# Log decays of the scan fetched by DMA for two heads at a time, clamped in place, with VectorE products over two heads per operation

## The chip, the cores and the metric

The kernel runs on one core of one Trainium2 chip. The metric is the device time of one execution in microseconds; the time before is 2823.64 us, the median of three runs (2823.5 to 2824.4).

## The reference, cut to what matters

A step of a two-layer model over 128 context tokens and 128 latent tokens (s = 0 and s = 1). Each layer projects the normalized tokens with `w_in`, and has an attention branch and a scan branch, which are merged and projected again. The scan branch has 64 heads of width 64 in 8 groups of 8 heads, runs forward and backward (d = 0 and 1), and has one chunk of 128 tokens:

```
acs        = cumsum(dt * a)                       # per head and token; from the end for d = 1
decay_in   = exp(acs[i] - acs[j]) where j <= i    # 128 x 128 for each head, d and s
y_diag     = (C B^T * decay_in) @ (x * dt)
y_off      = C @ start_state * exp(acs)
new state  = B^T @ (x * dt * exp(acs_last - acs))
```

All is float32. The kernel computes large products as three float32r products of high and low parts (hi*hi, hi*lo, lo*hi), and small ones as plain float32.

## The kernel before, in words

Five engine programs are written out by hand and run in order; semaphores join them. All weights stream through one pattern, the half step: SyncE loads 512 KB into one of five `raw` slots (L646), ScalarE writes the high part `w_h` (`hi_half`, L442), VectorE the low part `w_l` (`lo_half`, L449), and TensorE does the products (`mm_half`, L455): first those of the high part (L479 and L480, or L474 and L475), then, behind a wait for `lo_ready`, those of the low part (L490 or L486). `w_h` and `w_l` have four places, so ScalarE and VectorE can be at most some halves ahead of TensorE.

Everything else is hung behind half steps by number. `ssd_steps(q)` of each engine is a table from the number of a half to the work that the engine does right after its own part of that half. So work queued at step k on an engine stands ahead of that engine's part of half k + 1. During the 16 halves of a group's projections (8 channel-major ones of 24 products with 256 columns, 8 token-major ones of 12 products with 512 columns) the scan of the group before is done. There are 16 such stretches, 8 in each of two layers.

The scan of one group before the change, with q the group and h its head:

- TensorE step h: `decay` (L886, product at L898) waits for `exp_done`, and copies the cumulated log decays of head h over 128 partitions of an accumulator bank: 512 columns, a selecting column `sel` against `H`, which holds the high and low parts of the log decays of 64 heads.
- TensorE step 1: `y_start` (L902); step 2: `xt_T` (L911), 8 transposes of x, done with L750; step 4: `y_T(q - 1)` (L928), 8 transposes; step 4 + h: `y_diag(q, h)` (L919), 4 products at L753, behind `M_ready`; step 7: `banks_back`, a wait for `yT_read`; step 11: `final_states` (L941).
- ScalarE step 2 + h: `exp(q, h)` (L1255): four Relu of 128 x 128 that read the bank and clamp (L1263), and one Exp of 128 x 512 (L1267), into one of four buffers `E`. Step 3, behind `exp(q, 1)`: `xt_evac` (L1249, done at L1253), which waits for `xt_T`. Step 6: `y_hi(q - 1)`; step 13: `stores`.
- VectorE step 3 + h: `M(q, h)` (L1718): a product with dt (128 x 512), one with the masked C B^T (128 x 512) and a sum of the two directions (128 x 256); all VectorE tensor-tensor operations outside the halves have the line L1494, that of the helper `tt`. Step 2: `masked`; step 3, behind `M(q, 0)`: `y_off`; step 6, behind `M(q, 3)`: `y_lo(q - 1)` (L1759, done at L1763), which ends with `yT_read`; steps 11 and 12: `conv_1`, `conv_2` (L1538); step 14: `add_y`.
- GpSimd, in order: `xw` (L2044, two products of 128 x 512) as soon as `xt_evac` is done; `y` times the skip weight (L2050, two products) as soon as `y_T(q - 1)` is done; then DMAs of the states.

Before the groups, `log_decays` (L855) computes `H` with products at L866 in two copies, ScalarE and VectorE split it in `H_hi` and `H_lo`.

The lines that set the order around the change:

```
st = {0: [], 1: [lambda: y_start(q)], 2: [lambda: xt_T(q)], 11: [lambda: final_states(q)]}     # TensorE
st = {1: [lambda: z_silu(q)], 3: [lambda: xt_evac(q)], 13: [lambda: stores(q)]}                # ScalarE
    st[2 + h] = [lambda h=h: exp(q, h)] + st.get(2 + h, [])
st = {3: [lambda: y_off(q)], 14: [lambda: add_y(q)]}                                           # VectorE
    st[3 + h] = [lambda h=h: M(q, h)] + st.get(3 + h, [])
```

Of the kernel before, what the change touches and what calls it, by code (L numbers as in the profile page):

```python
# [17 lines left out]
ALU = mybir.AluOpType  # L18
# [14 lines left out]
HG = NH // NG  # L33
D_STATE = 128
# [36 lines left out]
K_ID, K_U, K_L, K_COS, K_SIN, K_MOD, K_SEL, K_WIDTH = 0, 128, 256, 384, 512, 640, 648, 712  # L71
# [120 lines left out]
def constants():  # L192
# [17 lines left out]
    for h in range(NH):  # L210
        k[h, K_SEL + h] = 1.0
        k[NH + h, K_SEL + h] = 1.0
# [51 lines left out]
def build(nc, a, o):  # L264
    with ExitStack() as ctx:
# [7 lines left out]
        x_dram = nc.dram_tensor("x_scratch", (2, TOK, D_MODEL), F32).ap()  # L273
        gate_dram = nc.dram_tensor("gate_scratch", (2, D_MODEL), F32).ap()
# [30 lines left out]
        E = [part(512).rearrange("p (d s n) -> p d s n", d=2, s=2) for _ in range(2)]  # L305
# [4 lines left out]
        E += [part(512).rearrange("p (d s n) -> p d s n", d=2, s=2) for _ in range(2)]  # L310
# [35 lines left out]
        sel32 = part(NH, 4864)  # L346
# [3 lines left out]
        cst = sb("cst", [P, K_SEL])  # L350
        ident, Umat, Lmat = cst[:, K_ID:K_ID + P], cst[:, K_U:K_U + P], cst[:, K_L:K_L + P]
        one = cst[0:P, K_U + P - 1:K_U + P]
        sel = sb("sel", [P, NH], F32R)
# [8 lines left out]
        H = sb("H", [P, 2, 2, P], F32R)  # L362
# [275 lines left out]
        def _(sp):  # L638
# [52 lines left out]
            sp.dma_start(cst[:], a["cst"][:, 0:K_SEL]).then_inc(s_("const_loaded"), DMA)  # L691
# [41 lines left out]
        def _(pe):  # L733
# [30 lines left out]
            def layer(L, more):  # L764
# [90 lines left out]
                def log_decays():  # L855
# [3 lines left out]
                    pe.wait_ge(s_("const_cast"), 1)  # L859
# [26 lines left out]
                def decay(q, h):  # L886

                    if h == 0:
                        pe.wait_ge(s_("H_ready"), L + 1)
                        if q == 0:  # L890
                            pe.wait_ge(s_("cb_even"), L * 4 + 4)
                            pe.wait_ge(s_("cb_odd"), L * 4 + 4)
                        else:
                            pe.wait_ge(s_("st_stored"), L * NG + q)
                    if h >= 2:
                        pe.wait_ge(s_("exp_done"), (L * NG + q) * HG + h - 1)
                    b = A[:, 2 + h % 2, :]
                    mm = pe.matmul(b, sel[:, q * HG + h:q * HG + h + 1].to_broadcast([P, P]), H[:].rearrange("p d s n -> p (d s n)"),  # L898
                                   start=True, stop=True, skip_group_check=True)
                    mm.then_inc(s_("decay_done"), 1)  # L900

                def y_start(q):  # L902

                    pe.wait_ge(s_("st_loaded"), (L * NG + q + 1) * DMA)
                    if q:
# [13 lines left out]
                def y_diag(q, h):  # L919
# [3 lines left out]
                    pe.wait_ge(s_("M_ready"), (L * NG + q) * HG + h + 1)  # L923
                    for s in range(2):
                        mm = fp32(A[:, s, h * HP:(h + 1) * HP], E[h % 4][:, 0, s, :], xt[:, s, h * HP:(h + 1) * HP], h == 0)
# [15 lines left out]
                def final_states(q):  # L941
                    pe.wait_ge(s_("exp_done"), (L * NG + q) * HG + HG)
# [164 lines left out]
        def _(act):  # L1107
# [38 lines left out]
            def layer(L, more):  # L1146
# [49 lines left out]
                def H_hi():  # L1196
                    act.wait_ge(s_("acsT_done"), L + 1)
                    act.activation(H[:].rearrange("p d s n -> p (d s n)"), A[:, 0, :], F.Copy).then_inc(s_("H_hi"), 1)

                def decays():  # L1200
# [7 lines left out]
                      38: [H_hi], 39: [lambda: bc_silu(2)]}  # L1208
                if L == 0:
# [7 lines left out]
                    act.wait_ge(s_("masks_loaded"), DMA)  # L1217
                    act.activation(sel[:], sel32, F.Copy).then_inc(s_("const_cast"), 1)
# [36 lines left out]
                def exp(q, h):  # L1255
                    G = L * NG + q
                    act.wait_ge(s_("decay_done"), G * HG + h + 1)
                    if h >= 4:
                        act.wait_ge(s_("y_part"), G * HG + h - 3)
                    e = E[h % 4]  # L1260
                    for d in range(2):
                        for s in range(2):
                            ins = act.activation(e[:, d, s, :], A[:, 2 + h % 2, (2 * d + s) * P:(2 * d + s + 1) * P],  # L1263
                                                 F.Relu, scale=-1.0, bias=SA[:, 2 * d + s, q * HG + h:q * HG + h + 1])
                    ch.link(ins)
                    ch.wait()
                    act.activation(e, e, F.Exp, scale=-1.0).then_inc(s_("exp_done"), 1)  # L1267
# [14 lines left out]
                def squares(q):  # L1282
                    act.wait_ge(s_("yz_ready"), L * NG + q + 1)
                    for s in range(2):
                        if s:
                            ch.wait()
                        ch.link(act.activation(E[0].rearrange("p d s n -> p (d s n)"), y[:, s], F.Square, accum_out=ss[:, s:s + 1]))
# [873 lines left out]
```

## Time and profile before

| | |
|---|---|
| median of three runs | 2823.64 us (2823.5 to 2824.4) |
| span of the profiled execution | 2823.8 us |
| TensorE busy | 2765.8 us, 98% |
| TensorE weight loads | 2352.6 us, 83% |
| VectorE busy | 1962.2 us, 69% |
| ScalarE busy | 1482.7 us, 53% |
| GpSimd busy | 186.6 us, 7% |
| DMA | 594.16 MB, mean 210 GB/s |
| granted TensorE clock, mean | 0.994 of full speed |

The span runs from the first to the last instruction of the profiled execution; the measured times of the runs lie within 0.8 us of it, so nothing of size lies around it. Matmuls are pipelined: the time that one takes of the engine is the distance from its start to the next one's start, not its duration. A share of busy time is a mean over stages with different limits.

### The profile page before, as it was taken

What the parts mean: (1) busy time and instruction counts of PE and PEld (TensorE: products, weight loads), DVE (VectorE), ACT (ScalarE), POOL (GpSimd) and SP (SyncE); (2) the same over time, 40 slices, a digit from 0 to 9 for tenths busy, and PEclk for the clock granted to TensorE, in tenths of its full rate; (3) what the DMA queues carried; (4) which work ended last, traced back from release to release, by engine and by line L of the source; (5) the groups of instructions that cost most, each with busy time, mean ns of one, the idle gap of its engine ahead of it and who ended that gap; (6) DMA issues with size and microseconds to landing.
All of it is one profiled execution on the core that took longest, in us unless ns stands there. A gap on an engine that the chain in (4) does not pass through costs nothing.

```text
span 2823.8 us, 40297 instructions
## 1 busy us (share of the span) xinstructions
PE 2765.8 (98%) x16160; PEld 2352.6 (83%) x16160; DVE 1962.2 (69%) x2434; ACT 1482.7 (53%) x2210; POOL 186.6 (7%) x243
## 2 busy tenths in 40 slices
PE   7999999999999999999999999999999999999998
PEld 4898898888777898877779888888888888897886
DVE  2488888887887445588875788988966644545554
ACT  3356777676333445534334577677744434545443
POOL 0000121111000000000010011111110000000000
PEclk8999999999999999999999999999999999999999
DMA  9944545556887554587895545554466665454664
GB/s 393 338 167 162 171 160 172 173 171 211 317 304 257 201 165 149 165 305 287 324 308 175 179 151 171 171 179 159 164 228 234 249 202 171 160 172 165 208 216 164
DMA packets 166330, 594.16 MB, mean 210 GB/s; under 512 B 19988, under 2 KB 22292, under 8 KB 165760
## 3 DMA queue, kind: packets, MB, share of 16 engines
q1 hardware_dynamic: 155376, 558.24, 56.5%
q0 software_dynamic: 10704, 33.34, 3.9%
q8 instruction: 127, 2.08, 0.3%
q14 instruction: 59, 0.48, 0.1%
q10 hardware_dynamic: 64, 0.02, 0.0%
HBM read 577.85 MB, written 13.66 MB: 209 GB/s over the span
## 4 chain that ended last, share of the span: by engine, by line
PE 89%; DVE 6%; DMA 2%; ACT 1%; issue 1%; SPq 0%; DVEq 0%; POOLq 0%; POOL 0%; ACTq 0%
PE PM L474 19%; PE PM L486 19%; PE PM L475 19%; PE PM L479 7%; PE PM L490 7%; PE PM L480 7%; PE A L753 5%; DMA Zt<-in_w_mod 2%; DVE w_l L452 2%; DVE X L1538 1%; DVE arena L1494 1%; PE PM L750 1%; PE A L750 1%; PE A L898 1%; PE A L505 1%
## 5 line engine op out<-in xcount | busy, mean ns | idle before, releaser
L452 DVE TENSOR_TENSOR w_l<-raw,w_h 128x1024 fp32r<-128x1024 f32 (+1 forms) x880 | 1052.0, 1210 | 726.3 <-ACT w_h L447 719.3
L447 ACT ACTIVATE w_h<-raw 128x1024 fp32r<-128x1024 f32 (+1 forms) x880 | 902.5, 1046 | 733.7 <-PE PM L486 518.9
L474 PE MATMUL PM<-w_h,hT_h 128*128 128x512 f32 x1408 | 562.6, 400 | 2.1 <-issue 1.6
L475 PE MATMUL PM<-w_h,hT_l 128*128 128x512 f32 x1408 | 549.7, 390 | 0.0
L479 PE MATMUL PM<-hT_h,w_h 128*128 128x256 f32 x1920 | 487.5, 292 | 5.1 <-ACT w_h L447 2.6
L480 PE MATMUL PM<-hT_l,w_h 128*128 128x256 f32 x1920 | 470.9, 283 | 0.0
L474 PE MATMUL PM<-w_h,Z 128*128 128x512 f32 x1024 | 403.4, 394 | 3.9 <-DVE arena L1494 2.8
L475 PE MATMUL PM<-w_h,Z 128*128 128x512 f32 x1024 | 399.2, 390 | 0.0
L479 PEld LDWEIGHTS PM<-hT_h,w_h 128*128 128x128 f32 x1920 | 367.4, 191 | 20.1 <-issue 11.4
L486 PE MATMUL PM<-w_l,hT_h 128*128 128x512 f32 x1408 | 377.4, 390 | 0.5 <-DVE w_l L452 0.5
L480 PEld LDWEIGHTS PM<-hT_l,w_h 128*128 128x128 f32 x1920 | 368.2, 192 | 6.2 <-issue 4.8
L474 PEld LDWEIGHTS PM<-w_h,hT_h 128*128 128x128 f32 x1408 | 264.8, 188 | 59.6 <-issue 7.3
L486 PEld LDWEIGHTS PM<-w_l,hT_h 128*128 128x128 f32 x1408 | 264.2, 188 | 57.8 <-DVE w_l L452 1.3
L475 PEld LDWEIGHTS PM<-w_h,hT_l 128*128 128x128 f32 x1408 | 264.8, 188 | 52.1 <-issue 0.5
L486 PE MATMUL PM<-w_l,Z 128*128 128x512 f32 x1024 | 274.2, 390 | 1.2 <-DVE w_l L452 1.2
L490 PE MATMUL PM<-hT_h,w_l 128*128 128x256 f32 x1920 | 270.1, 283 | 4.5 <-DVE w_l L452 4.3
L490 PEld LDWEIGHTS PM<-hT_h,w_l 128*128 128x128 f32 x1920 | 247.9, 192 | 6.2 <-DVE w_l L452 6.2
L474 PEld LDWEIGHTS PM<-w_h,Z 128*128 128x128 f32 x1024 | 192.3, 188 | 54.6 <-issue 11.0
L486 PEld LDWEIGHTS PM<-w_l,Z 128*128 128x128 f32 x1024 | 192.1, 188 | 42.3 <-DVE w_l L452 2.0
L475 PEld LDWEIGHTS PM<-w_h,Z 128*128 128x128 f32 x1024 | 192.3, 188 | 38.9
L1494 DVE TENSOR_TENSOR arena<-arena 128x512 f32<-128x512 f32 (+1 forms) x286 | 184.4, 645 | 9.8
L1263 ACT ACTIVATE arena<-A,SA 128x128 f32<-128x128 f32 x512 | 145.5, 370 | 35.7 <-PE A L753 22.7
(205 smaller groups left out, 2322.9 us busy)
## 6 DMA issues: line engine op xcount, KB each, us to landing
raw<-in_w_in SPq DMA_DIRECT2D x608, 512.0 KB, 3.8
raw<-in_w_ps SPq DMA_DIRECT2D x128, 512.0 KB, 4.6
Zt<-in_w_mod SPq DMA_DIRECT2D x96, 512.0 KB, 13.4
arena<-in_w_mod SPq DMA_DIRECT2D x80, 512.0 KB, 6.3
raw<-in_w_pa SPq DMA_DIRECT2D x64, 512.0 KB, 4.0
raw<-in_w_out SPq DMA_DIRECT2D x64, 512.0 KB, 5.6
arena<-in_states POOLq DMA_DIRECT2D x16, 512.0 KB, 3.7
out_states_out<-arena POOLq DMA_DIRECT2D x16, 512.0 KB, 2.9
```

The source lines that it names most:

```text
L447: act.activation(w_h[:, k % RING, :, 0:n], half_raw(k, n), ACT.Copy).then_inc(hi_ready, 1)
L452: dve.tensor_tensor(w_l[:, k % RING, :, 0:n], half_raw(k, n), w_h[:, k % RING, :, 0:n].bitcast(F32), ALU.subtract).then_inc(lo_ready, 1)
L474: pe.matmul(tok_out(s), hi[:, kt, tk], wh, start=kt == 0, stop=False, skip_group_check=True)
L475: pe.matmul(tok_out(s), lo[:, kt, tk], wh, start=False, stop=False, skip_group_check=True)
L479: pe.matmul(ch_out(t), wh[:, cs], hi[:, kt], start=kt == 0 and t % 2 == 0, stop=False, skip_group_check=True)
L480: pe.matmul(ch_out(t), wh[:, cs], lo[:, kt], start=False, stop=False, skip_group_check=True)
L486: mm = pe.matmul(tok_out(s), hi[:, kt, s * TOK:(s + 1) * TOK], wl, start=False, stop=kt == last_kt, skip_group_check=True)
L490: mm = pe.matmul(ch_out(t), wl[:, t * P:(t + 1) * P], hi[:, kt], start=False, stop=kt == last_kt, skip_group_check=True)
L750: return pe.transpose(out, in_, ident[0:in_.shape[0], 0:in_.shape[0]])
L753: return pe.matmul(out, lhsT, rhs, start=start, stop=stop, skip_group_check=True)
L1263: ins = act.activation(e[:, d, s, :], A[:, 2 + h % 2, (2 * d + s) * P:(2 * d + s + 1) * P], F.Relu, scale=-1.0, bias=SA[:, 2 * d + s, q * ...
L1494: return dve.tensor_tensor(out, a_, b_, op)
```

## The change

TensorE no longer copies the log decays over the partitions. `H` becomes one plain copy of 64 x 512, which ScalarE stores to a scratch tensor in device memory (`H_store`). For each pair of heads ScalarE's queue issues a DMA (`fetch`) that copies the pair's 1024 values over all 128 partitions into one of two buffers `decay_rows` (512 KB each, 32 for each layer). `clamp` does the four Relu of a head in that buffer; one Exp of 128 x 1024 for the pair writes `E`, which now has two buffers of a pair each. VectorE's `M` works on pairs, with operations of 128 x 1024, 128 x 1024 and 128 x 512.

The places move: on ScalarE, `clamp` for a pair's first head is at step 2 + 2p, for its second at 3 + 2p, followed by the Exp; `fetch` for the pair after next is at step 4 + 2p. On VectorE `M` of pair p is at step 4 + 2p. On TensorE both `y_diag` of pair p are at step 5 + 2p, `final_states` is at step 8 (from 11), and `stores` on ScalarE at 12 (from 13). The diff, cut to its core:

```diff
-                def decay(q, h):
...
-                    mm = pe.matmul(b, sel[:, q * HG + h:q * HG + h + 1].to_broadcast([P, P]), H[:].rearrange("p d s n -> p (d s n)"),
-                                   start=True, stop=True, skip_group_check=True)
...
-                    st = {0: [], 1: [lambda: y_start(q)], 2: [lambda: xt_T(q)], 11: [lambda: final_states(q)]}
+                    st = {1: [lambda: y_start(q)], 2: [lambda: xt_T(q)], 8: [lambda: final_states(q)]}
...
-                        st[h] = [lambda h=h: decay(q, h)] + st.get(h, [])
-                        st[4 + h] = st.get(4 + h, []) + [lambda h=h: y_diag(q, h)]
+                        at = 5 + h // 2 * 2
+                        st[at] = st.get(at, []) + [lambda h=h: y_diag(q, h)]
...
-                        for w in range(2):
-                            mm = fp32(A[NH * w:NH * w + NH, 0, ds * P:(ds + 1) * P], SA[:, 8 + ds, :], (Umat, Lmat)[ds // 2], ds == 0)
+                        mm = fp32(A[0:NH, 0, ds * P:(ds + 1) * P], SA[:, 8 + ds, :], (Umat, Lmat)[ds // 2], ds == 0)
...
+                def H_store():
+                    act.wait_ge(s_("H_ready"), L + 1)
+                    act.dma_start(acs_dram[L], H[:]).then_inc(s_("H_stored"), DMA)
+
+                def fetch(n):
+
+                    if n < NG * PAIRS:
+                        if n < 2:
+                            act.wait_ge(s_("H_stored"), (L + 1) * DMA)
+                        else:
+                            act.wait_ge(s_("exp_done"), L * NG * PAIRS + n - 1)
+                        rows_of = acs_dram[L, 2 * n:2 * n + 2].rearrange("h n -> (h n)")
+                        act.dma_start(decay_rows[n % 2], rows_of.unsqueeze(0).to_broadcast([P, 1024]))\
+                            .then_inc(s_(f"decays_loaded{n % 2}"), DMA)
...
+                def clamp(q, h):
...
+                    if h % 2 == 0:
+                        act.wait_ge(s_(f"decays_loaded{p % 2}"), (L * NG * PAIRS // 2 + n // 2 + 1) * DMA)
+                    for ds in range(4):
+                        ins = act.activation(rows_of[:, ds], rows_of[:, ds], F.Relu, scale=-1.0, bias=SA[:, ds, q * HG + h:q * HG + h + 1])
+                    ch.link(ins)
...
+                    if p >= 2:
+                        act.wait_ge(s_("y_part"), G * HG + 2 * p - 2)
                     ch.wait()
-                    act.activation(e, e, F.Exp, scale=-1.0).then_inc(s_("exp_done"), 1)
+                    act.activation(E[p % 2].rearrange("p h d s n -> p (h d s n)"), decay_rows[p % 2], F.Exp, scale=-1.0)\
+                        .then_inc(s_("exp_done"), 1)
...
+                    st = {1: [lambda: z_silu(q)], 3: [lambda: xt_evac(q)], 12: [lambda: stores(q)]}
+                    for p in range(PAIRS):
+                        at = 2 + 2 * p
+                        st[at] = [lambda p=p: clamp(q, 2 * p)] + st.get(at, [])
+                        st[at + 1] = [lambda p=p: clamp(q, 2 * p + 1), lambda p=p: exp(q, p)] + st.get(at + 1, [])
+                    for p in range(PAIRS):
+                        st[4 + 2 * p] = [lambda p=p: fetch(q * PAIRS + p + 2)] + st.get(4 + 2 * p, [])
...
+                    ev = E[p % 2].rearrange("p h d s n -> p h (d s) n")
+                    ch.link(tt(ev, ev, SA[:, 4:8, h:h + 2].rearrange("p q h -> p h q").unsqueeze(3).to_broadcast([P, 2, 4, P]), ALU.mult))
                     ch.wait()
+                    eh = E[p % 2].rearrange("p h d s n -> p h (d s n)")
+                    ch.link(tt(eh, eh, BCX[:, q:q + 2, :].rearrange("p d n -> p (d n)").unsqueeze(1).to_broadcast([P, 2, 4 * P]), ALU.mult))
                     ch.wait()
+                    ed = E[p % 2].rearrange("p h d s n -> p h d (s n)")
+                    tt(ed[:, :, 0], ed[:, :, 0], ed[:, :, 1], ALU.add).then_inc(s_("M_ready"), 1)
...
-                    for h in range(HG):
-                        st[3 + h] = [lambda h=h: M(q, h)] + st.get(3 + h, [])
+                    for p in range(PAIRS):
+                        st[4 + 2 * p] = [lambda p=p: M(q, p)] + st.get(4 + 2 * p, [])
```

`sel`, its load and its cast go away, and so does `H_lo`. `fetch(0)` and `fetch(1)` of a layer are issued by ScalarE at step 9 of the layer's first group stretch.

## Rows read from the trace of the kernel before

**Rows 1.** The page: span, and busy time of each engine

```profile
span 2823.8 us, 40297 instructions
PE 2765.8 (98%) x16160; PEld 2352.6 (83%) x16160; DVE 1962.2 (69%) x2434; ACT 1482.7 (53%) x2210; POOL 186.6 (7%) x243
```

**Rows 2.** Windows: length, busy PE PEld DVE ACT POOL, clock, DMA share, GB/s; sum of 16

```profile
345.20:400.90 55.70, 55.67 (x354) 49.11 (x353) 48.89 (x71) 40.52 (x75) 7.98 (x8) 1.00 0.50 170
...
sum 890.40, PE 888.87 PEld 774.68 DVE 771.41 ACT 642.14 POOL 131.70; mean PE 55.55 PEld 48.42 DVE 48.21 ACT 40.13 POOL 8.23
```

**Rows 3.** Groups by line and shape: TensorE products that the change removes or halves

```profile
L898 PE MATMUL A<-H,sel 128*128 128x512 f32 x128 | 50.1, 391 | 0.0
...
L753 PE MATMUL A<-cst,SA 128*64 128x128 f32 x32 | 2.2, 279 | 0.0
```

**Rows 4.** Timeline of TensorE, 345 to 401 us: start, length, line, count

```profile
353.09 0.39 PE L898 MATMUL A<-H,sel 128*128 128x512 f32 x1
353.32 1.03 PE L750 MATMUL PM<-cst,X 128*128 128x128 f32 x8
...
361.26 0.56 PE L753 MATMUL A<-X,arena 128*128 128x64 f32 x4
361.62 0.37 PE L479 MATMUL PM<-hT_h,w_h 128*128 128x256 f32 x1
...
363.61 1.12 PE L490 MATMUL PM<-hT_h,w_l 128*128 128x256 f32 x8
...
370.71 1.12 PE L490 MATMUL PM<-hT_h,w_l 128*128 128x256 f32 x8
...
372.25 0.48 PE L474 MATMUL PM<-w_h,hT_h 128*128 128x512 f32 x1
```

**Rows 5.** Timeline of ScalarE, the same stretch

```profile
354.39 1.02 ACT L1253 ACTIVATE X<-PM 128x1024 f32<-128x1024 f32 x1 [3.05 <-PE PM L750]
355.31 1.05 ACT L447 ACTIVATE w_h<-raw 128x1024 fp32r<-128x1024 f32 x1
```

**Rows 6.** Timeline of VectorE, the same stretch

```profile
350.82 0.68 DVE L1494 TENSOR_TENSOR arena<-arena,SA 128x512 f32<-128x512 f32 x1
...
356.40 1.42 DVE L452 TENSOR_TENSOR w_l<-raw,w_h 128x1024 fp32r<-128x1024 f32 x1 [1.78 <-ACT w_h L447]
357.74 1.53 DVE L1494 TENSOR_TENSOR arena<-arena,SA 128x512 f32<-128x512 f32 x1
...
361.51 0.68 DVE L1494 TENSOR_TENSOR arena<-arena,SA 128x512 f32<-128x512 f32 x1
362.23 2.60 DVE L1494 TENSOR_TENSOR arena<-arena 128x512 f32<-128x512 f32 x2
...
366.60 1.15 DVE L1494 TENSOR_TENSOR arena<-arena 128x512 f32<-128x512 f32 x2
367.67 1.65 DVE L1763 SCALAR_TENSOR_TENSOR Z<-PM,chw,Z 128x256 fp32r<-128x256 f32 x4
369.24 1.22 DVE L452 TENSOR_TENSOR w_l<-raw,w_h 128x1024 fp32r<-128x1024 f32 x1
```

**Rows 7.** Timeline of GpSimd, the same stretch

```profile
355.69 3.03 POOL L2044 TENSOR_TENSOR arena<-X,SA 128x512 f32<-128x512 f32 x2 [13.30 <-ACT X L1253]
361.60 2.94 POOL L2050 TENSOR_TENSOR X<-X,SA 128x512 f32<-128x512 f32 x2 [2.88 <-PE PM L750]
```

**Rows 8.** Groups by line and shape: a VectorE operation of 1024 elements

```profile
L1494 DVE TENSOR_TENSOR X<-X 128x1024 f32<-128x1024 f32 x16 | 19.6, 1225 | 0.5
```

**Rows 9.** Groups by line and shape: ScalarE's clamp and Exp

```profile
L1263 ACT ACTIVATE arena<-A,SA 128x128 f32<-128x128 f32 x512 | 145.5, 370 | 35.7 <-PE A L753 22.7 <-PE A L898 12.8
L1267 ACT ACTIVATE arena<-arena 128x512 f32<-128x512 f32 x128 | 81.0, 633 | 3.7
```

**Rows 10.** DMA issues: engine, count, KB each, median us to landing

```profile
arena<-in_states POOLq DMA_DIRECT2D x16, 512.0 KB, 3.7
...
arena<-in_final_norm_g POOLq DMA_DIRECT2D x1, 1024.0 KB, 5.6
```

More of the change, by code:

```diff
@@ L33 @@
 HG = NH // NG
+PAIRS = HG // 2
 D_STATE = 128
@@ L304, in build @@
         BC = BCX[:, 1:17]
-        E = [part(512).rearrange("p (d s n) -> p d s n", d=2, s=2) for _ in range(2)]
+        E = [part(1024).rearrange("p (h d s n) -> p h d s n", h=2, d=2, s=2)]
         xw = part(1024).rearrange("p (d n) -> p d n", d=2)
@@ L309, in build @@
         yo_b = part(512)
-        E += [part(512).rearrange("p (d s n) -> p d s n", d=2, s=2) for _ in range(2)]
+        E += [part(1024).rearrange("p (h d s n) -> p h d s n", h=2, d=2, s=2)]
+        decay_rows = [Zt[:, 7, :], Zt[:, 15, :]]
         def CB(q):
@@ L345, in build @@
         fng = part(2048, 5376)
[L346 removed]
         modg = part(512, 0).rearrange("p (t n) -> p t n", t=2)
         gbias = part(512).rearrange("p (t n) -> p t n", t=2)
[L350 removed]
+        cst = sb("cst", [P, K_WIDTH])
         ident, Umat, Lmat = cst[:, K_ID:K_ID + P], cst[:, K_U:K_U + P], cst[:, K_L:K_L + P]
         one = cst[0:P, K_U + P - 1:K_U + P]
[L353 removed]
         cond = sb("cond", [P, KT, 32])
@@ L689, in chunk @@
                     half(L, c, i, w, block)
-            sp.dma_start(cst[:], a["cst"][:, 0:K_SEL]).then_inc(s_("const_loaded"), DMA)
+            sp.dma_start(cst[:], a["cst"]).then_inc(s_("const_loaded"), DMA)
             for m in range(KT):
@@ L922, in y_diag @@
                         pe.wait_ge(s_("xt_ready"), L * NG + q + 1)
-                    pe.wait_ge(s_("M_ready"), (L * NG + q) * HG + h + 1)
+                    pe.wait_ge(s_("M_ready"), (L * NG + q) * PAIRS + h // 2 + 1)
                     for s in range(2):
-                        mm = fp32(A[:, s, h * HP:(h + 1) * HP], E[h % 4][:, 0, s, :], xt[:, s, h * HP:(h + 1) * HP], h == 0)
+                        mm = fp32(A[:, s, h * HP:(h + 1) * HP], E[h // 2 % 2][:, h % 2, 0, s, :], xt[:, s, h * HP:(h + 1) * HP], h == 0)
                     mm.then_inc(s_("y_part"), 1)
@@ L1253, in xt_evac, with exp @@
                     act.activation(xt[:], PM[:, 2:4, :], F.Copy).then_inc(s_("xt_ready"), 1)
-                def exp(q, h):
-                    G = L * NG + q
[L1257 to L1265, printed above, removed]
+                def clamp(q, h):
+                    p = h // 2
+                    n = q * PAIRS + p
+                    rows_of = decay_rows[p % 2].rearrange("p (h q n) -> p h q n", h=2, q=4)[:, h % 2]
+                    if h % 2 == 0:
[3 more added lines that the diff above has]
+                    ch.link(ins)
+                def exp(q, p):
+                    G = L * NG + q
+                    if p >= 2:
+                        act.wait_ge(s_("y_part"), G * HG + 2 * p - 2)
                     ch.wait()
-                    act.activation(e, e, F.Exp, scale=-1.0).then_inc(s_("exp_done"), 1)
+                    act.activation(E[p % 2].rearrange("p h d s n -> p (h d s n)"), decay_rows[p % 2], F.Exp, scale=-1.0)\
+                        .then_inc(s_("exp_done"), 1)
                 def y_hi(q):
@@ L1326, in ssd_body @@
                     ch.reset()
-                ssd_body(0, {0: [decays], 3: [lambda: center(3)], 5: [lambda: bc_silu(3), lambda: end_phase(act)], 8: [lambda: cb_odd(1)], 10: [lambda: cb_odd(3)],
+                ssd_body(0, {0: [decays], 3: [lambda: center(3)], 5: [lambda: bc_silu(3), lambda: end_phase(act)], 8: [lambda: cb_odd(1)], 9: [lambda: fetch(0), lambda: fetch(1)], 10: [lambda: cb_odd(3)],
                              12: [lambda: cb_odd(5)], 14: [lambda: cb_odd(7)]})
@@ L1991, in _ @@
                 pool.dma_start(x2[:, s], v).then_inc(s_("x_loaded"), DMA)
-            pool.dma_start(sel32, a["cst"][:, K_SEL:K_WIDTH]).then_inc(s_("masks_loaded"), DMA)
             wait_alone(pool, s_("half_exp_set"), 1)
```

57 lines of the change are left out of this document (17 added, 40 removed).

## The prediction

> **What bounds the kernel now.** I read the page first: TensorE is busy 98% of the span, VectorE 69%, ScalarE 53% [rows 1]. A share over nine stages says little, so the second view is the table of windows over the 16 stretches in which the scan runs. There TensorE is busy 55.67 of 55.70 us at the full granted clock, VectorE 48.9 and ScalarE 40.5 [rows 2]; all 16 together are 890 us, and the other stretches hold nothing that the change touches but the log decays. So TensorE sets the pace, and a product taken from it is worth its whole slot, as long as VectorE follows. Whether it follows is not told by 48.9 of 55.7 but by where that work stands, and for this I laid the timelines of the engines beside each other for one stretch, 345 to 401 us [rows 4 to 7]; the middle stretches repeat it within 0.1 us.
>
> What the reader is to see there: VectorE waits 1.78 us for the high part of half 4, and from 356.40 on it has work without a break. ScalarE makes that high part at 355.31, right behind `xt_evac`, which waited until TensorE had done the transposes of x (354.39) [rows 5, 6]. TensorE needs the low part of half 7 at 370.71; VectorE has it at 369.24 + 1.22 = 370.46 [rows 4, 6]. So the second engine is 0.25 us behind the first at that place, in a stretch where the mean leaves it 6.8 us.
>
> **The change part by part.** All times are in the one profiled execution, whose span of 2823.8 us is the median of the runs (2823.64) to 0.2 us.
>
> *Products taken from TensorE.* The copy at 353.09 is followed by the next product at 353.32: 0.23 us each [rows 4], eight a group, 1.84 us, and 128 in all [rows 3], 29.4 us. In `log_decays` 16 of 32 products go, of 2.2 us together [rows 3]; the two copies go to different columns and may run beside each other, so between 0 and 1.1 us; I take 0.5.
>
> *The place of VectorE's products.* This is the step that decides. Before, the product block of head 0 runs at 350.82, ahead of the wait for half 4 [rows 6]. After, the first block is the pair's at step 4, behind that wait, where the path is tight: from the wait to the low part of half 7 VectorE had three heads to do, now it has four. I work the chain out on the same clock, with TensorE's end of half 0 held where it is.
>
> 1. Three copies stand ahead of the x transposes, so these end 0.69 us earlier: `xt_evac` begins at 353.70, the high part of half 4 at 354.62, its low part at 355.71, and GpSimd's `xw` products run from 355.00 to 358.03 (before 355.69 to 358.72) [rows 5 to 7].
> 2. The first product of the block begins at 357.05. Before, its like began at 357.74 and took 1.53 instead of 0.68 us [rows 6]: it got going when GpSimd ended, at 358.72. Now GpSimd ends at 358.03, and 1024 elements take 1.225 us [rows 8] less the start-up of some 0.14 (the 512 took 0.55 of their 0.68 after 358.72), so it ends at 359.1.
> 3. Second product 359.15 to 360.37; the sum, 512 elements, 360.4 to 361.1. Low parts take 1.22, and an operation that needs nothing of the one ahead starts 0.08 before its end (367.67 + 1.65 against 369.24) [rows 6]: half 5 to 362.25, half 6 to 363.4. Second block 3.15 us to 366.45, `y_lo` 1.65 to 368.0, low part of half 7 to 369.25.
> 4. On top comes GpSimd's second pair of products, which starts after `y_T`. Five copies are gone ahead of it (1.15 us): 360.45 instead of 361.60, and now it meets the low parts of halves 5 and 6. Before, it made two operations of VectorE take 2.60 us, where the same two alone take 1.15 [rows 6]: 1.45 longer. Held once by each product, at 0.85 as in step 2 less the little that its own start covers, it is some 1.65. I take 1.55. The low part of half 7 is there at 370.8.
> 5. TensorE, with seven copies gone (1.61) and one `y_diag` moved behind half 7 (361.26 to 361.62, 0.36), would want it at 370.71 - 1.97 = 368.74 [rows 4]. It waits 2.1 us in all; about half of it falls at half 5, whose low part is wanted at 363.61 - 1.51 = 362.10 and comes at 363.1.
> 6. From there: half 7's second part at 370.85, 0.95 long, then two `y_diag` of 0.36: half 8 at 372.52, before 372.25 [rows 4]. From half 8 on both kernels have the same products (four `y_diag`, `final_states`), and VectorE has less to do.
>
> So a group gains 1.84 and waits 2.1: 0.27 us longer. The first and last group of a layer have other neighbours (no `y_T`, or other projections); I take them as the rest. 16 x 0.27 = 4.3, less 0.5: plus 3.8 us.
>
> *Cheaper VectorE operations.* A pair costs 2 x 1.225 + 0.68 instead of 2 x (0.68 + 1.15) = 3.66: 0.5 us less, 34 us over 64 pairs. It is in the chain above for two pairs; for the others TensorE is the later engine, and it is worth nothing. No row has an operation with this access pattern (two heads, four rows, a repeated column): from 1.225, the row of the plain one, to 1.37, twice the smaller one [rows 6, 8]; at 1.37 the two blocks add 0.6 to the chain. I take 1.225, nearest in shape.
>
> *ScalarE.* Four Relu took 145.5 / 128 = 1.14 us a head, and Exp 0.63 [rows 9]. From `decay_rows` no such Relu is in the trace: between 0.28 and the 0.37 of one alone, 1.14 to 1.48 a head; the Exp of 1024 between 1.05 (the high part, same width [rows 5]) and 1.27. What hides it: behind the high part of half 4 (355.6) ScalarE has two clamps, a high part and the Exp of the second pair, 1.14 + 0.95 + 1.14 + 1.05, done at 359.9 and wanted by VectorE's second block at 363.3 + 1.55 = 364.9; then a high part to 360.8, the clamp of head 4, and `y_hi`, taken as long as `y_lo` (1.65), to 363.6, while `y_lo` starts at 366.45 + 1.55 = 368.0. Without this cover of 4.4 us each us would be one of the path.
>
> *DMA.* 64 copies of 512 KB are 33.5 MB, some 38 GB/s on 170 in these stretches, with the DMA engines half busy [rows 2]. A load of this size lands after 3.7 us, and a copy of one row over all partitions, twice as big, after 5.6 [rows 10]. Issued at 355.6 it is waited for at 360.8, after 5.2 us: cost 0, from either row. `fetch` waits for an Exp that ScalarE itself has ended a high part earlier; behind it in the queue stands only the next clamp. What the issue itself takes of ScalarE's queue no row shows; up to 1 us a copy it has the same cover, and I take 0.
>
> *Removed waits.* ScalarE waits 35.7 us in all at its clamp [rows 9], all of it slack of an engine that is ahead: nothing.
>
> **A rule against it.** The row shows an operation of VectorE that ends 0.55 us after GpSimd's end, whatever its overlap [rows 6, 7]. The Trainium skill, "SBUF — State Buffer", section "Who interferes with whom", says the same in general: a VectorE instruction with two SBUF inputs and a GpSimd one that reads SBUF exclude each other for the whole instruction. The trace agrees (1.53 us for 0.68). If the two only slowed each other, the delays of 0.85 and 1.55 us in steps 2 and 4 would be about half, 1.2 us less a group, and the sum 2808.
>
> **Rivals.**
> 1. *The whole slot is gained*: VectorE or ScalarE turn out far enough ahead. For it: the 6.8 us that VectorE has left in a stretch. Against: half 7, where it has 0.25. 2823.8 - 29.9 = 2794.
> 2. *GpSimd holds VectorE less*, one hold of 0.85 fewer because its second pair falls elsewhere: 0.27 - 0.85 = -0.58 a group, 2823.8 - 9.3 - 0.5 = 2814. For: its start at 360.45 is within 0.05 us of the start of VectorE's sum, so a little decides what it meets. Against: either order there gives nearly the same end of the chain.
> 3. *The fetch comes late* (the other side). Place: clamp of head 4, then `y_hi`, then `y_lo`. It decides from 9.6 us to landing: the 5.2 to its wait, and the cover of 4.4. Each us beyond adds 16. At 11 us: 3.8 + 22, 2850. For: the copies share engines with weight loads. Against: 3.7 and 5.6 us.
> 4. *The paired operations cost as two*, +0.6 a group: 2837; a restart of TensorE after each wait would come to the same size.
>
> **How the numbers follow.** Forecast 0.60, at 2828, alone 2820 to 2836; rivals 0.08, 0.12, 0.10, 0.10. From 2811 to 2841 leaves out rival 1 and most of rival 3. What a measurement tells from no change is 0.2%, 5.6 us. Faster by that: rival 1, most of rival 2, a little of the forecast: 0.19. Slower: rivals 3 and 4, and the third of the forecast that lies above 2829.2: 0.42. Within: 0.39.
>
> **What would show it.** The group's period 55.8 to 56.4 us in the windows; TensorE waiting for `w_l` at L490 about 1 us at half 5 and 1 us at half 7 of each group, none such before; VectorE idle longer ahead of half 4; fetches landing under 6 us; ScalarE not waiting for them. Wrong it would be if the period fell to 54, if the wait were at another engine's tile (`decay_rows`, `M_ready`), or if VectorE's operations of 1024 were not 1.2 us.

## The result, and the profile after

The changed kernel takes 2834.95 us (median of five runs, 2833.84 to 2838.75), the kernel before 2824.40 beside it (2823.50 to 2825.32): ratio 1.0037, 95% interval 1.0025 to 1.0048. It is slower by more than the 0.2% that can be told from no change. The forecast was 2828 with a range of 2811 to 2841: the direction and the place are those of the prediction, the size, plus 10.5 us, is more than twice its plus 3.8.

The page of the changed kernel: its span, busy times, and the shares of the chain that ended last. The profiled execution took 2834.36 us.

```profile
span 2832.5 us, 39767 instructions
...
PE 2745.4 (97%) x16016; PEld 2335.2 (82%) x16016; DVE 1942.0 (69%) x2240; ACT 1485.2 (52%) x2145; POOL 194.8 (7%) x242
...
PE 81%; DVE 12%; DMA 2%; issue 2%; ACT 2%; SPq 0%; ACTq 0%; DVEq 0%; POOLq 0%; POOL 0%
```

TensorE is 20 us less busy than before [rows 1], and the span is 8.7 us longer: the products that went were replaced by waits, and by more than they had been.

The window of a middle stretch, from TensorE's end of half 0 to the next (columns as in [rows 2]):

```profile
345.85:401.91 56.06, 54.21 (x347) 47.95 (x346) 47.80 (x59) 40.66 (x72) 8.56 (x8) 1.00 0.63 206
```

A group takes 56.06 us where it took 55.77 (from one `xt_evac` to the next, 354.39 to 410.14 and on), so 0.29 more, at the full granted clock, and TensorE stands still for 1.85 us in it. TensorE's waits by tile, over the whole span (total, times, longest, us):

```profile
PE PM L488 <- DVE w_l L450: 31.2, 32, 2.3
...
PE PM L484 <- DVE w_l L450: 5.5, 5, 2.0
```

L488 and L484 are the low-part products that were L490 and L486: the waits are for VectorE's low parts, none for `decay_rows`, the fetches or `M_ready`. In the stretch that the prediction worked out they stand so (start, length; in brackets the idle time before and what ended it):

```profile
363.82 1.22 PE L488 MATMUL PM<-hT_h,w_l 128*128 128x256 f32 x8 [0.95 <-DVE w_l L450]
...
371.63 1.21 PE L488 MATMUL PM<-hT_h,w_l 128*128 128x256 f32 x8 [0.91 <-DVE w_l L450]
...
373.49 0.47 PE L472 MATMUL PM<-w_h,hT_h 128*128 128x512 f32 x1
```

They are at half 5 and half 7, and half 8 begins at 373.49. VectorE in the same stretch:

```profile
356.38 1.43 DVE L450 TENSOR_TENSOR w_l<-raw,w_h 128x1024 fp32r<-128x1024 f32 x1 [3.74 <-ACT w_h L445]
357.73 2.06 DVE L1500 TENSOR_TENSOR arena<-arena,SA 128x1024 f32<-128x1024 f32 x1
359.83 1.95 DVE L1500 TENSOR_TENSOR arena<-arena 128x1024 f32<-128x1024 f32 x2
361.69 4.05 DVE L450 TENSOR_TENSOR w_l<-raw,w_h 128x1024 fp32r<-128x1024 f32 x2
365.67 1.21 DVE L1500 TENSOR_TENSOR arena<-arena,SA 128x1024 f32<-128x1024 f32 x1
366.92 1.95 DVE L1500 TENSOR_TENSOR arena<-arena 128x1024 f32<-128x1024 f32 x2
368.79 1.65 DVE L1766 SCALAR_TENSOR_TENSOR Z<-PM,chw,Z 128x256 fp32r<-128x256 f32 x4
370.36 2.35 DVE L450 TENSOR_TENSOR w_l<-raw,w_h 128x1024 fp32r<-128x1024 f32 x2
```

The reader is to see one line at the top and then no gap: VectorE idles 3.74 us ahead of half 4 (1.78 before, [rows 6]), because `M` of the first pair now stands behind that wait, and is then busy without a break up to the low part of half 7. GpSimd in that stretch:

```profile
355.68 3.03 POOL L2046 TENSOR_TENSOR arena<-X,SA 128x512 f32<-128x512 f32 x2 [13.48 <-ACT X L1250]
361.15 3.52 POOL L2052 TENSOR_TENSOR X<-X,SA 128x512 f32<-128x512 f32 x2 [2.44 <-PE PM L748]
```

Its first pair of products ends at 358.71 and VectorE's first product, 1.22 us by itself, at 359.79; its second pair lies over the low parts of halves 5 and 6, which take 4.05 us for two, where two such low parts take 2.35 behind `y_lo` (370.36).

The groups by shape of ScalarE's clamp and Exp (busy, mean ns, idle before), and the fetches (count, KB each, median us to landing):

```profile
L1260 ACT ACTIVATE Zt<-Zt,SA 128x128 f32<-128x128 f32 x512 | 162.1, 390 | 0.0
L1268 ACT ACTIVATE arena<-Zt 128x1024 f32<-128x1024 f32 x64 | 67.9, 1060 | 36.8 <-PE A L751 35.0
```

```profile
Zt<-acs_scratch ACTq DMA_DIRECT2D x64, 512.0 KB, 3.9
```

The fetch lands after 3.9 us and the clamp never waits for it. That far the profile is the forecast. What the forecast had no term for is behind two of the longest waits, in the last group of layer 0 and of layer 1; the windows of 2 us around them (643 to 651, 2039 to 2045) have the granted clock as the third number from the end:

```profile
644.95 2.08 PE L484 MATMUL PM<-w_l,hT_h 128*128 128x512 f32 x4 [2.01 <-DVE w_l L450]
...
2041.72 1.20 PE L484 MATMUL PM<-w_l,hT_h 128*128 128x512 f32 x4 [2.01 <-DVE w_l L450]
```

```profile
643.00:645.00 2.00, 0.05 (x1) 0.05 (x1) 2.00 (x2) 2.00 (x6) 0.81 (x1) 0.98 0.34 119
645.00:647.00 2.00, 2.00 (x6) 1.63 (x6) 2.00 (x2) 1.81 (x5) 0.00 (x0) 0.50 0.52 154
647.00:649.00 2.00, 2.00 (x11) 1.90 (x10) 1.93 (x3) 0.34 (x1) 0.00 (x0) 0.50 0.74 268
649.00:651.00 2.00, 2.00 (x6) 1.61 (x5) 2.00 (x6) 2.00 (x4) 0.00 (x0) 0.50 0.27 107
...
2039.00:2041.00 2.00, 0.70 (x4) 0.23 (x2) 2.00 (x2) 2.00 (x7) 1.58 (x2) 1.00 0.73 242
2041.00:2043.00 2.00, 1.28 (x7) 1.11 (x8) 2.00 (x3) 2.00 (x6) 0.00 (x0) 1.00 0.24 39
2043.00:2045.00 2.00, 2.00 (x13) 1.77 (x13) 1.97 (x2) 1.79 (x4) 0.00 (x0) 1.00 0.92 285
```

TensorE waited 2.01 us for a low part at both places. After the first wait the granted clock is 0.50, the 1.2 GHz level, for some 6.8 us; after the second it stays at 1.00. Before, no window of the scans shows less than 0.9.

Laid against the trace of before, product by product, the 8.7 us are: 5.35 in the eight scan stretches of layer 0, 2.83 in those of layer 1, 0.63 between the layers, about -0.1 elsewhere. The two layers do the same work, so about 2.5 us of the first is that one stretch at the lower clock, and most of the 0.63 is another (windows at 1460 to 1464), behind a wait of 2.47 us that both kernels have. The medians differ by 10.5, and that is the same difference seen on other runs. The time of a run lies some 1.8 us above its span (2834.36 above 2832.5 in the profiled run). So the span of 2823.8 belongs to a run of about 2825.6 us (an estimate), 1.2 above the median of before, and the profiled run of the changed kernel lies 0.6 below its own median: 8.7 + 1.2 + 0.6 is 10.5. The prediction and the part ahead of it take the span for the median of the runs; that the two nearly agree is chance.

### The profile page after: what moved, and what is told of

It reads as the page before. It is cut to its first block, busy times and chain, and to the rows that moved or that the text cites. A ratio compares the mean times of both kernels' runs of the same rounds, so it can differ in the third digit from the quotient of the medians.

```text
span 2832.5 us, 39767 instructions
## 1 busy us (share of the span) xinstructions
PE 2745.4 (97%) x16016; PEld 2335.2 (82%) x16016; DVE 1942.0 (69%) x2240; ACT 1485.2 (52%) x2145; POOL 194.8 (7%) x242
## 3 DMA queue, kind: packets, MB, share of 16 engines
q8 instruction: 126, 2.06, 0.3%
## 4 chain that ended last, share of the span: by engine, by line
PE 81%; DVE 12%; DMA 2%; issue 2%; ACT 2%; SPq 0%; ACTq 0%; DVEq 0%; POOLq 0%; POOL 0%
PE PM L472 19%; PE PM L484 19%; PE PM L473 19%; PE PM L488 6%; PE PM L477 5%; PE PM L478 5%; PE A L751 5%; DVE arena L1500 5%; DVE w_l L450 4%; DVE X L1544 2%; DMA Zt<-in_w_mod 2%; PE A L748 1%; ACT w_h L445 1%; PE A L503 1%; PE PM L748 1%
## 5 line engine op out<-in xcount | busy, mean ns | idle before, releaser
L450 DVE TENSOR_TENSOR w_l<-raw,w_h 128x1024 fp32r<-128x1024 f32 (+1 forms) x880 | 1071.0, 1235 | 722.1 <-ACT w_h L445 715.0
L484 PE MATMUL PM<-w_l,hT_h 128*128 128x512 f32 x1408 | 378.5, 391 | 4.3 <-DVE w_l L450 4.3
L484 PEld LDWEIGHTS PM<-w_l,hT_h 128*128 128x128 f32 x1408 | 264.7, 188 | 62.2 <-DVE w_l L450 5.6
L488 PE MATMUL PM<-hT_h,w_l 128*128 128x256 f32 x1920 | 272.6, 285 | 31.2 <-DVE w_l L450 31.2
L488 PEld LDWEIGHTS PM<-hT_h,w_l 128*128 128x128 f32 x1920 | 247.2, 192 | 37.7 <-DVE w_l L450 37.7
L484 PE MATMUL PM<-w_l,Z 128*128 128x512 f32 x1024 | 274.1, 389 | 1.2 <-DVE w_l L450 1.2
L484 PEld LDWEIGHTS PM<-w_l,Z 128*128 128x128 f32 x1024 | 192.0, 188 | 42.3 <-DVE w_l L450 2.1
L1260 ACT ACTIVATE Zt<-Zt,SA 128x128 f32<-128x128 f32 x512 | 162.1, 390 | 0.0
L1500 DVE TENSOR_TENSOR arena<-arena 128x512 f32<-128x512 f32 (+2 forms) x158 | 146.7, 929 | 5.4
```

What stands on the lines that cost most here:

```text
L450: dve.tensor_tensor(w_l[:, k % RING, :, 0:n], half_raw(k, n), w_h[:, k % RING, :, 0:n].bitcast(F32), ALU.subtract).then_inc(lo_ready, 1)
L484: mm = pe.matmul(tok_out(s), hi[:, kt, s * TOK:(s + 1) * TOK], wl, start=False, stop=kt == last_kt, skip_group_check=True)
L488: mm = pe.matmul(ch_out(t), wl[:, t * P:(t + 1) * P], hi[:, kt], start=False, stop=kt == last_kt, skip_group_check=True)
L1260: ins = act.activation(rows_of[:, ds], rows_of[:, ds], F.Relu, scale=-1.0, bias=SA[:, ds, q * HG + h:q * HG + h + 1])
L1500: return dve.tensor_tensor(out, a_, b_, op)
```

## The experiments

My theory: VectorE's chain from its wait for half 4 to the low part of half 7 sets the stretch, by its place and by GpSimd's hold on it. The rivals were the fetch, the price of the paired operations and, later, another cause of the lower clock. All edits are to the changed kernel. The "period" is the time from one `xt_evac` to the next in the middle groups: 55.77 us before, 56.06 after.

**The first pair of blocks ahead of the wait.**

```diff
-                    for p in range(PAIRS):
+                    st[3] = st[3] + [lambda: M(q, 0)]
+                    for p in range(1, PAIRS):
                         st[4 + 2 * p] = [lambda p=p: M(q, p)] + st.get(4 + 2 * p, [])
```

> Theory: the path runs through VectorE, from its wait for the high part of half 4 to the low part of half 7, and it became too long because the product block of the first pair stands behind that wait. The block of pair 0 is put at step 3, behind y_off, where VectorE idles 3.7 us. Then no low part is late: the period of a middle group falls from 56.06 to 53.9 to 54.2 us (55.77 less eight copies of 0.23), TensorE's waits for w_l fall from 37 us in all to under 8, and the time is 2792 to 2804. Rival, the fetches or their traffic hold the scan back: the block waits for the same fetch as now, so at most the 4 us of the slow-clock stretch go, 2825 to 2837. Rival, the two-head operations cost too much: VectorE's work is the same, so it comes due elsewhere, 2815 to 2837.

2802.08 us (2801.82 to 2803.15), ratio to before 0.9919 (0.9904 to 0.9934): the time is in the theory's range, and faster than both kernels. The period of 54.44 is 0.2 above its range, and TensorE still waits 13.0 us for low parts (10.2 at L488, 2.8 at L484), where under 8 were expected. Moving one operation group by one step gives 33 us, 31 of them in the scans; some 2.5 of these are the stretch at the lower clock, which this profile does not have in its scans. VectorE's timeline shows where the group went:

```profile
347.56 1.23 DVE L1500 TENSOR_TENSOR arena<-arena,SA 128x1024 f32<-128x1024 f32 x1
348.82 1.95 DVE L1500 TENSOR_TENSOR arena<-arena 128x1024 f32<-128x1024 f32 x2
351.19 1.57 DVE L450 TENSOR_TENSOR w_l<-raw,w_h 128x1024 fp32r<-128x1024 f32 x1 [0.42 <-ACT w_h L445]
...
358.00 2.06 DVE L1500 TENSOR_TENSOR arena<-arena,SA 128x1024 f32<-128x1024 f32 x1
```

The pair fills the idle time ahead of half 4, of which 0.42 us are left. The second pair's first product is still held (2.06 for 1.22), and in the middle groups TensorE waits at half 7 alone, 0.48 us.

**GpSimd's second pair of products later.**

```diff
                     ins.then_inc(s_("xw_ready"), 1)
+                    wait_alone(pool, s_("y_part"), G * HG + 4)
                     if q:
```

> GpSimd's product of x with the skip weight (two operations) waits until TensorE has done four heads of the group, so it no longer falls on the low parts of halves 5 and 6. Theory, with the two engines shutting each other out: 1.6 us go from VectorE's path, TensorE's wait falls from 2.1 to about 0.6 a group, period 54.4 to 54.9, time 2803 to 2814. If they only slowed each other by half: 0.8 us a group, 2818 to 2824. If VectorE's path does not set the pace (fetch, clock): 2830 to 2837.

2814.63 us (2813.26 to 2815.86), ratio 0.9963 (0.9950 to 0.9976), period 55.22. The time is 0.6 us above what exclusion gave and 3.4 below the lower end of half slowing, and the period is 0.3 above exclusion's 54.4 to 54.9. By itself it lies where half slowing would put it; where the time went decides. TensorE reaches the low parts of halves 5 and 7 0.85 us earlier each, 1.70 together, which is exclusion's 1.6, and its waits at L488 fall from 31.2 to 6.5 us. But 0.7 us of that come back at the first half of the next stretch, where it now waits for ScalarE's high part, and 0.1 at a low part ahead of it:

```profile
393.77 0.36 PE L477 MATMUL PM<-hT_h,w_h 128*128 128x256 f32 x1 [0.43 <-ACT w_h L445]
```

The 20 us between the two times also hold the 2.5 us that the lower clock cost in the scans of the changed kernel.

**Both edits together.**

> The changed kernel with both single edits together: the first pair of blocks is built behind y_off (ahead of VectorE's wait for the rounded weights of half 4), and GpSimd starts its D term only when the group's products of y are done. In the kernel with the first edit alone (2802.08 us) TensorE still waited 10.2 us in 18 places for w_l at half 7, about 0.48 in each middle group, and there the second pair's first product is held by GpSimd's D term (1404 ns mean of the first products against 1217 of an undisturbed one). Theory (what is left is GpSimd's hold on VectorE): these waits go, a few tenths come back on ScalarE as in the second edit alone (TensorE waited 6.7 us for w_h there against 2.6): 2792 to 2798 us. Rival A (VectorE's chain is short of half 7 even without the hold): 2800 to 2804, waits of about 0.5 stay. Rival B (the D term, late, holds the second pair's later product, lo7 or the final sum instead): 2803 to 2810.

2795.77 us (2794.90 to 2797.28), ratio 0.9895 (0.9880 to 0.9910), period 54.11: the theory's number. A middle stretch, and VectorE and GpSimd in it:

```profile
342.00:396.11 54.11, 53.94 (x346) 47.77 (x345) 47.38 (x59) 40.54 (x72) 8.23 (x8) 1.00 0.61 213
```

```profile
356.16 1.22 DVE L1500 TENSOR_TENSOR arena<-arena,SA 128x1024 f32<-128x1024 f32 x1
357.41 1.95 DVE L1500 TENSOR_TENSOR arena<-arena 128x1024 f32<-128x1024 f32 x2
```

```profile
364.90 3.05 POOL L2054 TENSOR_TENSOR X<-X,SA 128x512 f32<-128x512 f32 x2 [12.74 <-PE A L751]
```

GpSimd starts at 364.90, and the product that took 2.06 us takes 1.22. TensorE is busy for 53.94 of 54.11 us, and a middle group is 1.66 us shorter than before: nearly the whole slot of the copies, 1.84, is gained. This is rival 1 of the prediction (2794), had by other means than it said.

**The fetches a step later, behind the Exp.**

```diff
-                        st[4 + 2 * p] = [lambda p=p: fetch(q * PAIRS + p + 2)] + st.get(4 + 2 * p, [])
+                        st[5 + 2 * p] = st.get(5 + 2 * p, []) + [lambda p=p: fetch(q * PAIRS + p + 2)]
```

> Each fetch is issued behind the Exp of step 5 + 2p instead of ahead of the clamp of step 4 + 2p, some 5 us later; nothing else changes. Theory: ScalarE waits about 3 us for the third pair's data, under a cover of 4.4 us before y_lo wants y_hi, so the time stays within 5 us of the changed kernel, 2832 to 2841. Rival, the fetch is on the path already: each us of delay is one of the group, 16 x 3 us more, 2870 to 2890.

2850.21 us (2847.49 to 2855.81), ratio 1.0095 (1.0078 to 1.0112), period 56.5 to 58.2: between theory and rival, a miss for both. ScalarE's waits in this kernel (total, times, longest), and one stretch of its timeline:

```profile
ACT Zt L1260 <- DMA Zt<-acs_scratch: 74.4, 32, 3.4
```

```profile
366.28 1.28 ACT L1260 ACTIVATE Zt<-Zt,SA 128x128 f32<-128x128 f32 x4 [2.13 <-DMA Zt<-acs_scratch]
...
375.70 1.28 ACT L1260 ACTIVATE Zt<-Zt,SA 128x128 f32<-128x128 f32 x4 [2.48 <-DMA Zt<-acs_scratch]
```

Two clamps a group wait 2 to 3.4 us. At halves 5 and 7 TensorE waits as in the changed kernel, 0.95 and 0.9: there the cover of 4.4 us holds. But ScalarE falls behind by these waits, and its high parts come late where the prediction did not look: TensorE then waits 0.70 us for a low part at 338.25 and 0.41 us for a high part at 345.35, in the token-major halves and at the first half of the next stretch:

```profile
338.25 1.21 PE L484 MATMUL PM<-w_l,hT_h 128*128 128x512 f32 x4 [0.70 <-DVE w_l L450]
345.35 0.36 PE L477 MATMUL PM<-hT_h,w_h 128*128 128x256 f32 x1 [0.41 <-ACT w_h L445]
```

So it is the early place that makes the fetch free: in the changed kernel one issued at 354.48 is used by the clamp at 361.58, 7.1 us later (forecast 5.2) for 3.9 to landing. The 4.4 us of cover behind it hold for half 7 alone.

**Products for one head at a time, in the changed kernel's place and in the early place.**

```diff
-                    ev = E[p % 2].rearrange("p h d s n -> p h (d s) n")
-                    ch.link(tt(ev, ev, SA[:, 4:8, h:h + 2].rearrange("p q h -> p h q").unsqueeze(3).to_broadcast([P, 2, 4, P]), ALU.mult))
...
+                    for j in range(2):
+                        e = E[p % 2][:, j]
+                        ev = e.rearrange("p d s n -> p (d s) n")
+                        ch.link(tt(ev, ev, SA[:, 4:8, h + j].unsqueeze(2).to_broadcast([P, 4, P]), ALU.mult))
...
```

> The product block keeps its place, but does its two heads one after the other with operations of 512, 512 and 256 elements, as before the change. Theory: two blocks stand on the path, each 0.45 to 0.55 us longer, so the period grows by 0.9 to 1.1 and the time is 2847 to 2856. If VectorE's blocks are off the path, or the two-head operations save nothing: 2832 to 2838.

2858.37 us (2856.45 to 2862.53), ratio 1.0119 (1.0104 to 1.0134): 2.4 us above the theory's range.

> The first pair of blocks early, as in the kernel of 2802.08 us, but VectorE's products for one head at a time, as the kernel before forms them (six operations for two blocks in place of three). By the rows of the kernel with products by head, six operations take 2 x (0.68 + 0.69 + 0.42) = 3.58 us against 1.22 + 1.22 + 0.69 = 3.13 for three, and the gaps between them add some tenths. Theory (only what lies in VectorE's chain between the rounded weights of half 4 and lo7 counts; there only the second pair is left): the second pair's 0.5 to 0.8 us shows at half 7, where TensorE already waits 0.48, and the first pair's is covered by VectorE's idle time: 0.5 to 1.0 us a group more, 2810 to 2819 us, against 23 us that the same edit cost with the first pair late. Rival A (each operation's price counts wherever it stands): 20 us or more, 2822 to 2828. Rival B (the cover takes all): 2801 to 2805.

2815.09 us (2814.82 to 2817.90), ratio 0.9966 (0.9953 to 0.9979), period 55.39: the time is in the theory's range. But the two kernels do not show that the early place hides the price. The edit costs 23.4 us with the first pair late and 13.0 with it early; in a group that has the full clock it costs 0.97 us late (57.03 against 56.06) and 0.95 early (55.39 against 54.44). What differs is the clock. Of the 0.95, 0.31 falls at half 4, whose low part comes later behind the longer first pair, 0.45 at half 7 and 0.19 at the first half of the next stretch. So the paired operations are worth about 1 us a group in either place, and rival A, whose 20 us were taken from the 23, is not excluded as a mechanism. The miss of the late kernel is the clock as well. Its layer 1 has groups of 57.03 and 59.05 us in turn; TensorE waits 2.12 to 2.77 us in each, and behind every other wait the windows show the lower clock:

```profile
1775.00:1777.00 2.00, 2.00 (x11) 2.00 (x11) 1.93 (x4) 0.05 (x1) 0.00 (x0) 0.50 1.00 350
...
1834.00:1836.00 2.00, 2.00 (x19) 2.00 (x19) 1.91 (x4) 1.59 (x2) 0.00 (x0) 1.00 0.88 326
```

11 products in 2 us in one group, 19 in the next, for the same wait (2.13 us) ahead.

**The longest waits taken away, left alone, and measured again.** First the early place only in the groups where TensorE's wait was 2 us or more:

```diff
+                    early = q in (0, NG - 1)
+                    if early:
+                        st[3] = st[3] + [lambda: M(q, 0)]
-                    for p in range(PAIRS):
+                    for p in range(int(early), PAIRS):
```

> The changed kernel, with the first pair of blocks early only in the first and the last group of each layer (4 of 16 groups), where TensorE's wait for w_l was longest (2.31 and 2.01 us in one piece), the only long ones in the scans. The middle groups keep their two waits of 0.9 us. A group gains 1.5 us on the kernel before when its first pair is early and loses 0.3 when it is not: 4 x 1.8 = 7.3 us less than the changed kernel's 2834.95. Theory of the clock (the stretch at 1.2 GHz in layer 0's last group is there because TensorE stood still for 2.0 us ahead of it): this stretch goes too, another 3.4 us: 2822 to 2826, with no row at a granted clock of 0.50 in the scans. Rival (the stretch at the lower clock is set by something else in that place or time): 2826.5 to 2829.5, and the profile shows such a stretch in the scans or right behind them all the same.

2821.28 us (2820.07 to 2823.44), ratio 0.9987 (0.9978 to 0.9997): no window of its scans is under 0.9, as the theory said, and it is 0.7 us below the range. The first group gains more than I had taken (2.1 us against before, and the changed kernel loses 0.4 there). Four of sixteen groups undo the whole loss. Then the reverse, `early = q < NG - 1`, which leaves only the waits of 2.01 us in the last groups:

> The kernel with the first pair of blocks early (2802.08 us), with the first pair late again in the last group of each layer alone, where TensorE then waits 2.01 us in one piece. These two groups lose about 1.8 us each: 2805.7 without any stretch at the lower clock. Theory (a long wait in the scans can bring one on, and does so only sometimes): 2805 to 2810, and where the profile shows a granted clock of 0.50 in the scans it begins within a few us behind one of these two waits, nowhere else. Rival (the stretch has another cause): rows at 0.50 stand in the middle groups, or ahead of the wait.

2806.74 us (2805.61 to 2808.34), ratio 0.9936 (0.9921 to 0.9951): in the range, but neither wait was followed by the lower clock, so that this run says nothing for or against its cause. And the changed kernel itself, unedited:

> The changed kernel itself, without an edit, for a second profile. In its first profile the scans of layer 0 end 3.9 us later in their last group, of which a stretch of 6.5 us at a granted clock of 0.50 behind TensorE's wait of 2.01 us makes some 3.4; behind the same wait of layer 1 there was none. If such a stretch is set by the wait every time, it is there again in the same place and not in layer 1: 2834 to 2836. If it comes behind some of these waits and not behind others, it can be missing (about 2831) or stand elsewhere behind one of the waits of 2.0 us or more (q = 0, q = 7, the start of layer 1). In both cases the middle groups keep their 56.06 us.

2834.99 us (2830.55 to 2838.12), ratio 1.0033 (1.0019 to 1.0047); the middle groups again 56.06. In this profile (span 2836.3) three of the four long waits are followed by the lower clock, the one of layer 1's last group among them:

```profile
2042.00:2044.00 2.00, 1.09 (x3) 0.90 (x4) 2.00 (x3) 2.00 (x5) 0.00 (x0) 0.71 0.19 29
2044.00:2046.00 2.00, 2.00 (x10) 1.81 (x8) 1.97 (x2) 0.77 (x3) 0.00 (x0) 0.50 0.87 274
2046.00:2048.00 2.00, 2.00 (x7) 1.71 (x7) 1.97 (x5) 1.38 (x2) 0.00 (x0) 0.50 0.65 227
```

So the stretch is not tied to a place. Over all profiles, 30 waits of 2.0 us or more stand in the scans, and 15 of them were followed by it: 4 of 8 in the two profiles of the changed kernel, 10 of 16 with products by head, 1 of 6 in the kernels with later fetches and with late last groups. In the scans without such a wait, before's and those of five edited kernels, there was none. So in the scans it comes behind some of these waits and nowhere else; what decides which is open.

A wait of 2 us is not needed for it, though. Ahead of the scans each layer has a place where TensorE waits 1.35 us for a low part and 0.26 us again behind the eight products. In 7 of the 22 cases (11 profiles, two layers) the lower clock followed, in the kernel before too (at 181 us), and it cost some 1.5 us. In the kernel with GpSimd later it stands so:

```profile
1563.69 1.21 PE L488 MATMUL PM<-hT_h,w_l 128*128 128x256 f32 x8 [1.34 <-DVE w_l L450]
1565.16 0.36 PE L477 MATMUL PM<-hT_h,w_h 128*128 128x256 f32 x1 [0.26 <-issue]
```

```profile
1565.50:1567.50 2.00, 2.00 (x12) 2.00 (x11) 0.46 (x2) 1.99 (x5) 0.00 (x0) 0.50 0.84 289
```

The scans have no wait between 1.3 and 2.0 us, so they can't show where it begins.

## Why the prediction was right or wrong, point by point

On the changed kernel's axis half 0 ends at 345.84, 0.65 later than on before's; that is taken off here.

- *Products off TensorE*: right. In the kernel with both edits, where little else is late, the scans of the two layers are 14.5 and 14.4 us shorter than before, 28.9 for 128 copies, forecast 29.4. `log_decays` gives nothing measurable instead of 0.5.
- *The place*: right, step by step. `xt_evac` at 353.73 (forecast 353.70), low part of half 4 at 355.73 (355.71), first product ended 359.14 (359.1), the sum at 361.13 (361.1), low part of half 7 there at about 370.9 (370.8). The waits are 0.95 and 0.91, 1.86 in all where the sum had 2.1; what TensorE spends more on at half 5 shortens the wait at half 7.
- *Net 0.27 a group*: 0.29 measured in the middle groups, and that they lie so near is luck, since two errors cancel. Half 8 begins at 372.84, 0.59 after before's, forecast 0.27: the low-part products of half 7 start 0.13 later than forecast, take 0.10 more behind their wait (1.21 in the row for 1.12), and two `y_diag` take 0.81 instead of 0.72. Behind half 8 the changed kernel makes up 0.30, which the forecast put at nothing. It is not the other place of `final_states`: that takes TensorE 1.31 us at step 8 instead of 1.71 at step 11, but the product behind it 0.3 more, and from half 8 to half 15 the two kernels come out even to 0.03. It is the first half of the next stretch. Before (first two lines), its first product starts 1.10 us after the start of the four low-part products ahead of it and is 0.08 longer, held by ScalarE's high part, which is done at 397.86; after (last two), it starts after 0.90:

```profile
396.91 1.07 PE L486 MATMUL PM<-w_l,hT_h 128*128 128x512 f32 x4
398.01 0.36 PE L479 MATMUL PM<-hT_h,w_h 128*128 128x256 f32 x1
...
398.12 1.07 PE L484 MATMUL PM<-w_l,hT_h 128*128 128x512 f32 x4
399.02 0.28 PE L477 MATMUL PM<-hT_h,w_h 128*128 128x256 f32 x1
```

- *First and last group "as the rest"*: wrong in size. At the full clock the first group of a layer loses 0.43 us, the last but one 0.57 and the last 0.34, and not 0.27. The first and the last have waits of one piece, of 2.31 and 2.01 us, and behind the first and the last but one nothing is made up at the next stretch. A layer loses 2.83 us so, 5.7 for both, where the forecast had 4.3.
- *The term that was missing* is the granted clock, and it is where most of the size failed. The sum prices a wait at its length. Two stretches at 0.50 cost about 3.1 of the 8.7 us in the first profile (2.5 in the scan, 0.6 between the layers). I had not looked at what one wait of 2 us does, because the middle stretch splits it in two of 0.9. With the 1.4 us of the groups at the ends and the 0.5 of `log_decays` this is the whole of the 4.9 by which the span grew more than forecast, to 0.1.
- *GpSimd's hold*: exclusion, not slowing. The row: VectorE's first product began 0.98 us before GpSimd's end and ended 1.08 us after it, nearly its whole 1.22; while GpSimd ran it got almost nowhere, and with GpSimd moved the like takes 1.22 us. The second low part of halves 5 and 6 ends 1.07 us after GpSimd's second pair too (365.74 and 364.67). The hold of halves 5 and 6 is 1.70 us (4.05 for 2.35), forecast 1.55. The Trainium skill, "SBUF — State Buffer", section "Who interferes with whom", states that exclusion: a VectorE instruction with two SBUF inputs contends with a GpSimd one that reads SBUF, for ports that only one of them has at a time. The trace agrees, by these rows and by the 1.70 us that TensorE gained at halves 5 and 7 when GpSimd's second pair was moved; slowing by half would have given some 0.8.
- *Paired operations*: 1.225 right (1248 and 1426 ns in the mean, 1.22 where nothing holds them). Rival 4's 1.37 is out, its other half (a restart) is real at 0.1 us a wait.
- *ScalarE and the fetch*: a clamp takes 1.26 us and Exp 1.06, inside the bounds; the fetch landed after 3.9, ScalarE's queue was held 0.33 us by each issue. Cost 0, right. The stated point of decision was wrong: the prediction put it at 9.6 us to landing, 4.4 us after the clamp wants the data, but fetches that came 2 to 3.4 us late already cost 15 us, since the cover was counted for half 7 alone and not for the halves behind it.

## What to carry to other kernels

When work moves between engines, look for the engine's own wait it is queued behind: the same operation ahead of or behind one wait was worth 33 us here, more than the operations that were taken from TensorE. Work that has its inputs early belongs ahead of the wait. A wait in one piece can cost more than its length: two of 0.9 us cost 1.9 here, while one of 2.0 us cost up to 2.5 more and one of 2.3 up to 3.0 more. And compare stretches at the same granted clock: one edit cost 23.4 us in one kernel and 13.0 in another, but the same in a group.

## What was not expected of the hardware

TensorE's granted clock went to the 1.2 GHz level behind 15 of 30 waits of 2.0 to 2.8 us in the scans, with TensorE busy up to the wait and again after it; each time 1.7 or 3.4 us' worth of clock were lost. Ahead of the scans it did so behind 7 of 22 waits of 1.35 us with one of 0.26 behind them. This fits the scatter of the changed kernel's time (2830.6 to 2838.8 in ten runs), where the one with both edits, which has no such wait in its scans, lies within 2.4 us. And GpSimd's second pair of products was itself stretched, 3.52 us against 2.94 [rows 7], where VectorE's low parts of 1024 elements lay over it: the hold goes both ways.
